# Gated recurrence: both directions of a level in one product, the decays of the keys and the decay products on GpSimd, the decays of the queries on VectorE

## The chip, the cores and the metric

The kernel runs on one core of a Trainium2 chip. The metric is the device time of one execution in microseconds (us). The core has a matrix engine (PE in the rows; PEld is its weight load), VectorE (DVE), ScalarE (ACT), GpSimd (POOL) and SyncE (SP, which issues the DMAs). Each engine takes its instructions in program order and waits on semaphores that the others raise.

## The reference, cut to what matters

The program is a stack of blocks (a pooling and gated recurrence mixer, attention, a state space layer, feed-forward layers) on 512 latent and 256 context positions of width 1024. The change touches the gated recurrence of the first block alone:

```python
HG_HEADS, HG_HEAD_DIM = 4, 128
def step(S, inp):                       # one chunk of positions
    qc, kc, vc, gc = inp
    b = jnp.cumsum(gc, axis=1)
    dec = jnp.exp(jnp.where(causal, b[:, :, None] - b[:, None, :], -jnp.inf))
    a = jnp.einsum('bthd,btshd->btsh', qc, dec * kc[:, None])
    o = jnp.einsum('btsh,bshe->bthe', a, vc) + jnp.einsum('bthd,bhde->bthe', qc * jnp.exp(b), S)
    S = jnp.exp(b_last)[..., None] * S + jnp.einsum('bshd,bshe->bhde', kc * jnp.exp(b_last[:, None] - b), vc)
    return S, o
# forward and backward in time, over context and latent positions:
y_lat = readout(o_lf + flip(o_lb), g_l, u_l)
y_ctx = readout(o_cf + flip(o_cb), g_c, u_c)
```

A query at position t meets a key at position s with the product of all gates f between them, in each of the 128 channels apart.

## The kernel before

The 768 positions (TA) are cut in six chunks (NCH) of 128 (CH). Instead of the exponentials of the reference, the kernel builds the 128x128 matrix of a chunk by doubling. At level l (0 to 6) a stretch of 2·half positions, half = 1, 2, 4 ... 64 (`LEVELS`), is two halves; the products between a query of one half and a key of the other are right at the moment at which the query holds the gates of its own half and the key the gates of its own. So a level is: TensorE multiplies the keys with the queries (`level`, in PSUM), then `step` multiplies one half of the queries and the other half of the keys, in place, by the gate product of the half (`prod`, which lies in `z` at level 0 and in `hg_t` after it), and the gate products themselves are multiplied in pairs (the "tree", 768 elements at level 0, 384, 192 ... 12 after it). Direction d = 0 runs forward, d = 1 backward; each has keys `hg_k` and queries `hg_q` of its own.

Before the change, TensorE makes two products for each chunk and level: all queries for d = 0 (L1684), and for d = 1 the first halves (L1687), written over that part of the result. VectorE does the rest of a level: for each direction a multiplication of 384 query elements (L1864) and of 384 key elements (L1865), between them the tree (L1869), and a predicated copy (`mask`, L1891) that takes what belongs to the level out of PSUM into `hg_a`. Levels 5 and 6 are taken by ScalarE (`block`, L1802 and L1803). The product of level -1, a position with itself (`diag`, L1746), is taken by VectorE (L1923).

The four heads follow each other; buffers of two heads exist. In the loop of head h the tail of head t = h - 1 is laid between the levels: the keys are transposed (`tail_k`, L1699), copied by ScalarE (`k_tok`, L1819), multiplied with the values (L1706), VectorE carries the state from chunk to chunk (`chain`, L1909), TensorE makes the output (`tail_o`, L1718 and L1720, three chunks after level 2, three after level 3), ScalarE squares it (L1836), TensorE sums it (L1736), ScalarE takes logarithm and exponential (L1838, L1839), VectorE scales (L1948), makes the first queries of the next head (`queries`, L1876), and gates the output (`gated`, L1881); ScalarE rounds it (`mix_hi`, L1845) and VectorE takes the rest (`rest`, L1885). After head 3 comes a tail alone, with two pooling results (`pool_hi` L1808, `pool_lo` L1895), and the next matrix product, whose first steps (`lead`, L556 to L558) fill gaps of it. That product's weights are split in two parts by GpSimd, which has no other work here: a TENSOR_SCALAR (L497) and a TENSOR_TENSOR (L501) for each chunk of weights. Its order is that of the program: the splits of this product stand behind those of the one before. All orders here are written out by hand; no scheduler moves anything.

## Time and profile before

| | us |
|---|---|
| median of 3 runs | 3226.78 (3225.2 to 3228.63) |
| profiled execution, whole | 3226.71 |
| profiled execution, its span | 3224.8 |
| PE busy in the span | 3139.6 (97%) |
| the recurrence, first product of head 0 to last key step of head 3 | 251.2 to 374.6 |
| its tail, until the next product runs alone | to about 402 |

The page gives the busy time of each engine over the whole span, in which this stage is one twenty-fifth. What the stage is bound by is read from the rows of the stage: how full an engine is there, what the chain that ended last runs through, and which engine waits for which.

### The profile page before, as it was taken

To read this page: it belongs to the slowest core of one execution; us is meant where nothing else is said; L and a number is where in the kernel's file an instruction comes from. 1 tells how busy PE (TensorE), PEld (TensorE's weight loads), DVE (VectorE), ACT (ScalarE), POOL (GpSimd) and SP (SyncE) were. 2 spreads that over 40 slices of the span, in tenths; PEclk is the share of its full clock that TensorE was granted. 3 is DMA by queue.
4 is the path that set the end of the run, shared out by engine and by line. 5 is a ranking of instruction groups with operands and counts; after the bars stand their busy time and mean duration, and the time that the engine had idled before them with its cause. 6 is when DMAs were issued, how large, how long until landed. Compare 5 with 4: busy or idle time off the path is not lost.

```text
span 3224.8 us, 41253 instructions
## 1 busy us (share of the span) xinstructions
PE 3139.6 (97%) x15768; PEld 2601.9 (81%) x15768; DVE 1606.6 (50%) x2482; ACT 915.7 (28%) x1665; POOL 1653.9 (51%) x880
## 2 busy tenths in 40 slices
PE   8999989999999999999999999999999999999998
PEld 4889877888999856788878888788888788888887
DVE  5887668722232864311147767535531466645521
ACT  3122221111353453111123355322211214722210
POOL 2440045665778404466655633466665563066664
PEclk9999999999999999999999999999999999999999
DMA  5540026642454201233222211223232222022331
GB/s 220 196 145 14 8 85 221 235 133 91 140 182 159 69 7 46 79 97 105 99 85 85 93 53 40 65 92 98 98 109 88 87 96 68 9 92 96 98 108 69
DMA packets 84554, 319.31 MB, mean 99 GB/s; under 512 B 9201, under 2 KB 10865, under 8 KB 83377
## 3 DMA queue, kind: packets, MB, share of 16 engines
q1 hardware_dynamic: 84400, 317.20, 29.6%
q8 instruction: 105, 1.72, 0.2%
q14 instruction: 49, 0.39, 0.0%
HBM read 315.06 MB, written 2.10 MB: 98 GB/s over the span
## 4 chain that ended last, share of the span: by engine, by line
PE 89%; DVE 6%; ACT 2%; issue 2%; POOL 1%; DMA 1%; SPq 0%; DVEq 0%; POOLq 0%; ACTq 0%
PE two L384 17%; PE two L385 17%; PE two L386 17%; PE two L529 7%; PE two L531 7%; PE two L530 7%; PE two L2304 1%; PE two L2284 1%; PE two L1684 1%; PE two L2892 1%; PE two L1687 1%; PE two L2894 1%; PE two L2427 1%; PE two L2893 1%; PE two L2452 1%
## 5 line engine op out<-in xcount | busy, mean ns | idle before, releaser
L384 PE MATMUL two<-h_hi,w_hi 128*128 128x512 f32 x2096 | 825.1, 394 | 4.4 <-DVE hid_lo L2005 3.4
L386 PE MATMUL two<-h_hi,w_lo 128*128 128x512 f32 x2096 | 816.7, 390 | 0.0
L385 PE MATMUL two<-h_lo,w_hi 128*128 128x512 f32 x2000 | 779.3, 390 | 0.0
L301 POOL TENSOR_TENSOR w_lo<-w_raw,w_hi 128x1024 fp32r<-128x1024 f32 x292 | 712.5, 2441 | 41.5 <-ACT w_hi L408 11.7
L295 POOL TENSOR_SCALAR w_hi<-w_raw 128x1024 fp32r<-128x1024 f32 x272 | 291.3, 1071 | 663.0 <-issue 323.8
L384 PEld LDWEIGHTS two<-h_hi,w_hi 128*128 128x128 f32 x2096 | 394.1, 188 | 91.1 <-issue 3.9
L386 PEld LDWEIGHTS two<-h_hi,w_lo 128*128 128x128 f32 x2096 | 393.9, 188 | 82.2
L385 PEld LDWEIGHTS two<-h_lo,w_hi 128*128 128x128 f32 x2000 | 376.1, 188 | 77.9 <-issue 1.4
L497 POOL TENSOR_SCALAR w_hi<-w_raw 128x1408 fp32r<-128x1408 f32 (+1 forms) x105 | 133.4, 1270 | 524.6 <-PE two L531 421.9
L501 POOL TENSOR_TENSOR w_lo<-w_raw,w_hi 128x1408 fp32r<-128x1408 f32 (+1 forms) x111 | 329.4, 2969 | 23.7 <-DVE zx L3164 8.9
L529 PE MATMUL two<-hid_hi,w_hi 128*128 128x512 f32 x704 | 274.2, 390 | 0.0
L531 PE MATMUL two<-hid_hi,w_lo 128*128 128x512 f32 x704 | 274.1, 389 | 0.0
L530 PE MATMUL two<-hid_lo,w_hi 128*128 128x512 f32 x704 | 274.0, 389 | 0.0
L2003 DVE TENSOR_TENSOR two<-wk,two 128x512 f32<-128x512 f32 (+1 forms) x66 | 40.0, 607 | 301.2 <-PE two L386 265.6
L3212 DVE SCALAR_TENSOR_TENSOR wk<-two,vec,wk 128x511 f32<-128x511 f32 (+1 forms) x176 | 131.9, 750 | 97.9 <-ACT wk L3190 85.1
L531 PEld LDWEIGHTS two<-hid_hi,w_lo 128*128 128x128 f32 x704 | 132.2, 188 | 27.5
L530 PEld LDWEIGHTS two<-hid_lo,w_hi 128*128 128x128 f32 x704 | 132.2, 188 | 27.4
L529 PEld LDWEIGHTS two<-hid_hi,w_hi 128*128 128x128 f32 x704 | 132.2, 188 | 27.3
L1112 DVE SCALAR_TENSOR_TENSOR ada_junk<-ada_raw,ada_c 128x1024 f32<-128x1024 f32 x64 | 109.1, 1757 | 18.2 <-DMA ada_raw<-ada 18.1
L3206 DVE TENSOR_TENSOR two<-two,rstd 128x512 f32<-128x512 f32 x88 | 61.2, 695 | 95.8 <-PE two L386 95.8
L3190 ACT ACTIVATE wk<-two,vec 128x512 f32<-128x512 f32 x88 | 60.7, 690 | 164.5 <-DVE two L3206 164.5
L1995 ACT CAST hid_hi<-two 128x512 fp32r<-128x512 f32 (+1 forms) x44 | 25.8, 587 | 267.1 <-DVE two L2003 267.1
(607 smaller groups left out, 5702.9 us busy)
## 6 DMA issues: line engine op xcount, KB each, us to landing
w_raw<-w_f0u SPq DMA_DIRECT2D x88, 512.0 KB, 3.5
row_raw<-ada SPq DMA_DIRECT2D x48, 512.0 KB, 5.2
w_raw<-w_ssm SPq DMA_DIRECT2D x48, 512.0 KB, 3.5
w_raw<-w_f0d SPq DMA_DIRECT2D x32, 704.0 KB, 4.1
w_raw<-w_f1u SPq DMA_DIRECT2D x44, 512.0 KB, 3.5
w_raw<-w_f2u SPq DMA_DIRECT2D x44, 512.0 KB, 3.5
w_raw<-w_f3u SPq DMA_DIRECT2D x44, 512.0 KB, 3.5
ada_raw<-ada SPq DMA_DIRECT2D x32, 512.0 KB, 3.6
```

The source lines that it names most:

```text
L295: nc.gpsimd.tensor_scalar(hi[:, 0:self.kt], w_raw[j][:, 0:self.kt], 1.0, 1.0, ALU.mult, ALU.mult).then_inc(hi_done, 1)
L301: nc.gpsimd.tensor_tensor(lo[:, 0:self.kt], w_raw[j][:, 0:self.kt], hi[:, 0:self.kt].bitcast(f32), ALU.subtract).then_inc(split_done, 1)
L384: nc.tensor.matmul(dst, w_h[:, k], hi, start=kk == 0, stop=False)
L385: nc.tensor.matmul(dst, w_h[:, k], lo, start=False, stop=False)
L386: last = nc.tensor.matmul(dst, w_l[:, k], hi, start=False, stop=kk == self.parts * self.kt - 1)
L497: nc.gpsimd.tensor_scalar(hi, raw, 1.0, 1.0, ALU.mult, ALU.mult).then_inc(hi_done, 1)
L501: nc.gpsimd.tensor_tensor(lo, raw, hi.bitcast(f32), ALU.subtract).then_inc(split_done, 1)
L529: nc.tensor.matmul(self.out(t), w_h[:, k], hi, start=kk == 0, stop=False)
L530: nc.tensor.matmul(self.out(t), w_h[:, k], lo, start=False, stop=False)
L531: last = nc.tensor.matmul(self.out(t), w_l[:, k], hi, start=False, stop=kk == self.parts * self.kt - 1)
L1112: nc.vector.scalar_tensor_tensor(self.bufs.junk[v][:], self.bufs.raw[j][:], 1.0, self.bufs.c[:, v], ALU.mult, ALU.mult, accum_out=mods[sel ...
L3212: nc.vector.scalar_tensor_tensor(wk[n][:, back:TL], g.out(n)[:, 0:TL - back], self.col(i, n, j), wk[n][:, back:TL], ALU.mult, ALU.add).the ...
```

## The change

The keys of both directions of a buffer now lie side by side (`hg_kk`), the queries too, with the directions exchanged (`hg_qq`), and `hg_t` has a buffer for each parity of the head.

ScalarE puts, for each level, the half of the keys of d = 0 and the half of d = 1 that count into one tile (`joined`, into `hg_kc`, two buffers). TensorE multiplies that with the fitting halves of the queries (`both`), in one product of 128 columns for each chunk; only level 0 of head 0 is still made in two. GpSimd multiplies the keys and makes the tree, VectorE only the queries and the masks. The diagonal is copied by ScalarE, whole, and what is not the diagonal is written over later.

```diff
+        hg_kc = [arena(f"hg_kc{i}", [P, TA], 3 * i * K) for i in range(2)]
+        hg_t = [arena(f"hg_t{b}", [P, 2, TA], (12 if b else 24) * K) for b in range(2)]
...
                 def level(h, l):
...
+                    else:
+                        pe.wait_ge(*upto(self.kc, 7 * h + l + 1))
+                        for c in range(NCH):
+                            last = nc.tensor.matmul(dst[:, c], hg_kc[(7 * h + l) % 2][:, c * CH:(c + 1) * CH], both(hg_qq[b][:, 0, c * CH:(c + 1) * CH], half, CH), start=True, stop=True)
+                    last.then_inc(self.in_ps[0], 1)
...
+            def pool(self, pool):
+                for h in range(HEADS):
+                    for l in range(7):
+                        n, t = TA // (2 * LEVELS[l]), self.prod(h, l)
+                        if l:
+                            pool.wait_ge(*self.tree_ready(h, l))
+                        else:
+                            pool.wait_ge(*upto(self.k_ready, 2 * h + 2))
+                            pool.wait_ge(*self.ready("diag", h))
+                            if h >= 2:
+                                pool.wait_ge(*upto(self.q_stepped, 7 * (h - 1)))
+                        if (h, l) == (0, 0):
+                            pool.wait_ge(*self.ready("level", 0, 0))
+                        pool.wait_ge(*upto(self.kc, 7 * h + l + 1))
+                        for d in range(2):
+                            k = hg_k[h % 2][d].rearrange("p (n s t) -> p n s t", s=2, t=LEVELS[l])[:, :, d]
+                            last = nc.gpsimd.tensor_tensor(k, k, t[:, d, :, 1 - d:2 - d].to_broadcast([P, n, LEVELS[l]]), ALU.mult)
+                        last.then_inc(self.k_stepped[0], 1)
+                        if l == 6 and h >= 2:
+                            pool.wait_ge(*upto(self.chained, h - 1))
+                        nxt = t_ends(h % 2) if l == 6 else self.prod(h, l + 1, flat=True)
+                        nc.gpsimd.tensor_tensor(nxt, t[:, :, :, 0], t[:, :, :, 1], ALU.mult).then_inc(self.tree[0], 1)
+
+            def joined(self, act, h, l):
+                if 7 * h + l >= 3:
+                    act.wait_ge(*self.ready("level", (7 * h + l - 2) // 7, (7 * h + l - 2) % 7))
+                if l:
+                    act.wait_ge(*upto(self.k_stepped, 7 * h + l))
+                    src, scale, bias = both(hg_kk[h % 2][:, 0], LEVELS[l], TA), 1.0, 0.0
+                else:
+                    src, scale, bias = both(z[:, 9 + 4 * h], 1, TA), -1.0, ones[:, 0:1]
+                dst = hg_kc[(7 * h + l) % 2][:, :].rearrange("p (n s t) -> p n s t", s=2, t=LEVELS[l])
+                nc.scalar.activation(dst, src, ACT.Identity, scale=scale, bias=bias).then_inc(self.kc[0], 1)
...
                 def step(h, l):
...
+                    if l:
+                        dve.wait_ge(*self.tree_ready(h, l))
+                    else:
+                        dve.wait_ge(*upto(self.q_ready, 2 * h + 2))
+                    dve.wait_ge(*self.ready("level", h, l))
                     for d in range(2):
...
-                        nc.vector.tensor_tensor(q[:, :, qs], q[:, :, qs], t[:, :, ks:ks + 1].to_broadcast([P, n, half]), ALU.mult)
-                        nc.vector.tensor_tensor(k[:, :, ks], k[:, :, ks], t[:, :, qs:qs + 1].to_broadcast([P, n, half]), ALU.mult).then_inc(self.stepped[0], 1)
...
+                        q = views(hg_q[h % 2][d], l)[:, :, 1 - d]
+                        last = nc.vector.tensor_tensor(q, q, t[:, d, :, d:d + 1].to_broadcast([P, n, LEVELS[l]]), ALU.mult)
+                    last.then_inc(self.q_stepped[0], 1)
```

On TensorE, levels 2 and 3 of head 0, before (`hg_stepped` counts the steps of VectorE, `hg_masked` the masks):

```order
L1684 MATMUL two<-hg_q_143,hg_k_147 128x128 [waits hg_stepped,hg_masked]
L1684 MATMUL two<-hg_q_143,hg_k_147 128x128 x5
L1687 MATMUL two<-hg_q_144,hg_k_148 128x16x4 [waits hg_stepped]
L1687 MATMUL two<-hg_q_144,hg_k_148 128x16x4 x5
L1684 MATMUL two<-hg_q_143,hg_k_147 128x128 [waits hg_stepped,hg_masked]
L1684 MATMUL two<-hg_q_143,hg_k_147 128x128 x5
```

The same place now:

```order
L1699 MATMUL two<-hg_qq_143,hg_kc_147 128x128 [waits hg_kc,hg_stepped,hg_masked]
L1699 MATMUL two<-hg_qq_143,hg_kc_147 128x128 x5
L1699 MATMUL two<-hg_qq_143,hg_kc_148 128x128 [waits hg_kc,hg_stepped,hg_masked]
L1699 MATMUL two<-hg_qq_143,hg_kc_148 128x128 x5
```

Twelve products of a level have become six, and they wait for ScalarE's tile too.

On GpSimd, where the recurrence begins, before; there are only the splits of weights:

```order
L295 TENSOR_SCALAR w_hi_54<-w_raw_52 128x1024 [waits raw_ready3,chunk_done]
L301 TENSOR_TENSOR w_lo_56<-w_raw_52,w_hi_54 128x1024 [waits hi_done]
L497 TENSOR_SCALAR w_hi_53<-w_raw_49 128x1024 [waits chunk_done,raw_ready0]
L501 TENSOR_TENSOR w_lo_55<-w_raw_49,w_hi_53 128x1024 [waits hi_done]
L497 TENSOR_SCALAR w_hi_54<-w_raw_50 128x1024 [waits chunk_done,raw_ready1]
L501 TENSOR_TENSOR w_lo_56<-w_raw_50,w_hi_54 128x1024 [waits hi_done]
```

The same engine now, at the end of head 3 (84 instructions of the recurrence stand between L301 above and L497):

```order
L1825 TENSOR_TENSOR hg_kk_146<-hg_kk_146,hg_t_150 128x6x64 [waits hg_kc,hg_tree]
L1825 TENSOR_TENSOR hg_kk_146<-hg_kk_146,hg_t_150 128x6x64
L1830 TENSOR_TENSOR small<-hg_t_150 128x12 [waits hg_chained]
L497 TENSOR_SCALAR w_hi_53<-w_raw_49 128x1024 [waits chunk_done,raw_ready0]
L501 TENSOR_TENSOR w_lo_55<-w_raw_49,w_hi_53 128x1024 [waits hi_done]
L497 TENSOR_SCALAR w_hi_54<-w_raw_50 128x1024 [waits chunk_done,raw_ready1]
L501 TENSOR_TENSOR w_lo_56<-w_raw_50,w_hi_54 128x1024 [waits hi_done]
L497 TENSOR_SCALAR third_hi<-w_raw_51 128x1024 [waits hg_o_ready,raw_ready2]
```

The first two splits of the next product have moved from ahead of the recurrence to behind it, where the third already was.

On ScalarE, head 1 from its fourth level on (`hg_half_read` now counts the key steps of GpSimd):

```order
L1842 ACTIVATE hg_kc_148<-hg_kk_146 128x768 [waits hg_half_read,hg_in_ps]
L1894 ACTIVATE z<-two 128x768 [waits hg_o_ready]
L1842 ACTIVATE hg_kc_147<-hg_kk_146 128x768 [waits hg_half_read,hg_in_ps,hg_o_sq]
L1899 ACTIVATE z<-two,epsv 128x768 [waits hg_in_ps]
L1900 ACTIVATE z<-z 128x768 [waits hg_sum_read]
L1842 ACTIVATE hg_kc_148<-hg_kk_146 128x768 [waits hg_half_read,hg_in_ps]
L1842 ACTIVATE hg_kc_147<-z,ones 128x768 [waits hg_in_ps]
```

The joined tiles of levels 5 and 6 stand behind the square and the logarithm of the head before, where there was nothing that a level waited for.

## Rows read from the trace of the kernel before

**Rows 1.** Windows: length, busy us of PE, PEld, DVE, ACT, POOL, granted clock

```profile
314.00:344.00 30.00, 29.10 (x245) 27.83 (x245) 26.71 (x53) 8.76 (x15) 0.00 (x0) 1.00 0.01 1
```

**Rows 2.** Chain that ended last, in time: start, us, what; head 0, head 1

```profile
268.62 0.57 DVE hg_q L1864
...
301.48 1.34 PE two L1684 x12
302.82 1.29 PE two L1687 x12
```

**Rows 3.** Timeline of PE: diagonal products of heads 0 to 3, then `tail_k`

```profile
251.21 2.84 PE L1746 MATMUL two<-z,hg_k 128*128 128x128 f32 x24
275.54 2.90 PE L1746 MATMUL two<-z,hg_k 128*128 128x128 f32 x24
306.80 2.90 PE L1746 MATMUL two<-z,hg_k 128*128 128x128 f32 x24
339.57 2.90 PE L1746 MATMUL two<-z,hg_k 128*128 128x128 f32 x24
373.72 0.74 PE L1699 MATMUL two<-ident,hg_k 128*128 128x128 f32 x5 [0.23 <-DVE hg_k L1865]
```

**Rows 4.** Groups by line, 254 to 392 us: busy us, mean ns | idle before

```profile
L1864 DVE TENSOR_TENSOR hg_q<-hg_q,hg_t 128x384 f32<-128x384 f32 x48 | 28.7, 598 | 8.2 <-PE two L1684 7.0 <-PE two L1687 0.3
L1865 DVE TENSOR_TENSOR hg_k<-hg_k,hg_t 128x384 f32<-128x384 f32 x48 | 26.5, 553 | 0.0
L1891 DVE COPY_PREDICATED hg_a<-hmask,two 128x768 f32<-128x768 uint32 x20 | 20.7, 1034 | 0.0
L1876 DVE TENSOR_TENSOR hg_q<-z 128x768 f32<-128x768 f32 x6 | 5.5, 952 | 0.0
L1792 ACT ACTIVATE hg_k<-z,ones 128x768 f32<-128x768 f32 x6 | 5.3, 930 | 0.0
```

**Rows 5.** GpSimd groups by form, whole span, and one instruction of the timeline

```profile
L301 POOL TENSOR_TENSOR x_lo<-w_raw,x_hi 128x1024 fp32r<-128x1024 f32 x22 | 52.7, 2407 | 8.6 <-ACT x_hi L408 8.5
L501 POOL TENSOR_TENSOR x_lo<-w_raw,x_hi 128x1408 fp32r<-128x1408 f32 x8 | 26.2, 3280 | 1.2 <-ACT x_hi L581 1.0
970.12 3.23 POOL L501 TENSOR_TENSOR w_lo<-w_raw,w_hi 128x1408 fp32r<-128x1408 f32 x1
```

**Rows 6.** Timelines of GpSimd and VectorE at 364 us and at 76 us

```profile
363.21 1.04 POOL L497 TENSOR_SCALAR third_hi<-w_raw 128x1024 fp32r<-128x1024 f32 x1 [108.18 <-PE two L1720]
364.33 2.35 POOL L501 TENSOR_TENSOR third_lo<-w_raw,third_hi 128x1024 fp32r<-128x1024 f32 x1
364.49 2.60 DVE L1864 TENSOR_TENSOR hg_q<-hg_q,hg_t 128x384 f32<-128x384 f32 x1 [0.54 <-PE two L1684]
76.42 1.54 POOL L295 TENSOR_SCALAR w_hi<-w_raw 128x1024 fp32r<-128x1024 f32 x1 [4.81 <-issue]
76.97 2.06 DVE L1112 SCALAR_TENSOR_TENSOR ada_junk<-ada_raw,ada_c 128x1024 f32<-128x1024 f32 x1
78.05 3.25 POOL L301 TENSOR_TENSOR w_lo<-w_raw,w_hi 128x1024 fp32r<-128x1024 f32 x1
```

**Rows 7.** Timelines of both at 2985 us; `two` lies in PSUM

```profile
2984.88 2.40 POOL L301 TENSOR_TENSOR w_lo<-w_raw,w_hi 128x1024 fp32r<-128x1024 f32 x1
2985.24 1.65 DVE L3212 SCALAR_TENSOR_TENSOR wk<-two,vec,wk 128x511 f32<-128x511 f32 x2 [0.96 <-ACT wk L3190]
```

**Rows 8.** Timeline of VectorE in head 1: the chain of states

```profile
288.34 2.53 DVE L1909 SCALAR_TENSOR_TENSOR h_st<-h_st,small,two 128x128 f32<-128x128 f32 x8
```

**Rows 9.** Timelines of VectorE and ScalarE in the tail

```profile
374.53 0.95 DVE L1881 TENSOR_TENSOR z<-z 128x768 f32<-128x768 f32 x1
375.52 0.83 ACT L1845 CAST mix_hi<-z 128x768 fp32r<-128x768 f32 x1 [1.04 <-DVE z L1881]
376.38 0.96 DVE L1885 TENSOR_TENSOR mix_lo<-z,mix_hi 128x768 fp32r<-128x768 f32 x1 [0.90 <-ACT mix_hi L1845]
378.50 1.94 DVE L1895 SCALAR_TENSOR_TENSOR mix_lo<-two,vec,mix_hi 128x768 fp32r<-128x768 f32 x2 [1.15 <-ACT mix_hi L1808]
```

More of the change, by code:

```diff
@@ L1567, in build, with both @@
         TAIL_POOL = {2: (0,), 3: (1,), 4: (2, 3)}
+        def both(v, half, n):
+            return bass.AP(v.tensor, v.offset, [list(v.ap[0]), [2 * half, n // (2 * half)], [TA + half, 2], [1, half]])
         class Hgrn(Phase):
@@ L1578, in __init__ @@
                 self.tree = cnt.take("hg_tree", 7 * n)
-                self.stepped, self.half_in = cnt.take("hg_stepped", 14 * n), cnt.take("hg_half_read", 7 * n)
+                self.q_stepped, self.k_stepped = cnt.take("hg_stepped", 7 * n), cnt.take("hg_half_read", 7 * n)
+                self.kc = cnt.take("hg_kc", 7 * n)
                 self.diag, self.masked, self.blocks = cnt.take("hg_diag", n), cnt.take("hg_masked", 5 * n), cnt.take("hg_blocks", 2 * n)
@@ L1674, in level @@
                     dst = open_slot("level", h, l)
[L1675 to L1688 removed]
+                    if l:
+                        pe.wait_ge(*upto(self.q_stepped, 7 * h + l))
+                    else:
+                        pe.wait_ge(*upto(self.q_ready, 2 * h + 2))
+                    if (h, l) == (0, 0):
+                        pe.wait_ge(*upto(self.k_ready, 2 * h + 2))
+                        first = lambda a: a.rearrange("p (n s t) -> p n s t", s=2, t=half)[:, :, 0]
+                        for c in range(NCH):
+                            k, q = hg_k[b][0][:, c * CH:(c + 1) * CH], hg_q[b][0][:, c * CH:(c + 1) * CH]
+                            nc.tensor.matmul(dst[:, c], k, q, start=True, stop=True)
+                        for c in range(NCH):
+                            k, q = hg_k[b][1][:, c * CH:(c + 1) * CH], hg_q[b][1][:, c * CH:(c + 1) * CH]
+                            last = nc.tensor.matmul(first(dst[:, c]), k, first(q), start=True, stop=True)
+                    else:
+                        pe.wait_ge(*upto(self.kc, 7 * h + l + 1))
+                        for c in range(NCH):
+                            last = nc.tensor.matmul(dst[:, c], hg_kc[(7 * h + l) % 2][:, c * CH:(c + 1) * CH], both(hg_qq[b][:, 0, c * CH:(c + 1) * CH], half, CH), start=True, stop=True)
+                    last.then_inc(self.in_ps[0], 1)
                 def turned(dst, src, n):
@@ L1696, in tail_k @@
                     dst = open_slot("k", t, d)
[L1697 removed]
+                    pe.wait_ge(*upto(self.k_stepped, 7 * t + 7))
                     for i, c in enumerate(self.order(d)[:-1]):
@@ L1811, in act @@
                 act.wait_ge(*self.gate)
+                act.sem_inc(self.kc[0], 1)
                 for h in range(HEADS + 1):
                     t = h - 1
+                    if h < HEADS:
+                        act.wait_ge(*self.ready("diag", h))
+                        nc.scalar.copy(hg_a[h % 2][:, :, :], self.chunks("diag", h)).then_inc(self.diag[0], 1)
+                        self.joined(act, h, 1)
                     if t >= 0:
@@ L1820, in act @@
                     if h < HEADS:
+                        self.joined(act, h, 2)
                         act.wait_ge(*self.ready("v", h))
@@ L1824, in act @@
                         nc.scalar.copy(v_tok[h % 2][:, :, :], self.chunks("v", h)).then_inc(self.v_read[0], 1)
+                        self.joined(act, h, 3)
                     else:
@@ L1832, in act @@
                             pool_hi(g)
+                        self.joined(act, h, 4)
+                    sq = z[:, 10 + 4 * t]
                     if t >= 0:
-                        sq = z[:, 10 + 4 * t]
                         act.wait_ge(*upto(self.o_ready, t + 1))
                         sig(nc.scalar, nc.scalar.activation(sq, self.slot("o", t)[:, 0:TA], ACT.Square), self.o_sq)
+                    if h < HEADS:
+                        self.joined(act, h, 5)
+                    if t >= 0:
                         act.wait_ge(*self.ready("sum", t))
@@ L1840, in act @@
                     if h < HEADS:
+                        self.joined(act, h, 6)
+                        if h + 1 < HEADS:
+                            self.joined(act, h + 1, 0)
                         block(h, 5)
@@ L1900, in chain @@
                         dve.wait_ge(*self.ready("kv", t, d))
-                    dve.wait_ge(*upto(self.tree, 7 * t + 7))
+                    dve.wait_ge(*self.tree_ready(t, 7))
                     if t >= 1:
```

51 lines of the change are left out of this document (14 added, 37 removed).

## The prediction

> **What bounds the kernel now.** I read first how full each engine is in this stage, then the chain that ended last, then the waits. In 30 us of the third head TensorE is busy 29.1, VectorE 26.7, ScalarE 8.8, GpSimd 0.0 [rows 1]. So the reader is to see two nearly full engines and two idle ones. The chain in time runs through VectorE's steps in head 0 (268.62) and through TensorE's products in head 1 (301.48, 302.82) [rows 2]: head 0 has no tail work of another head, and there VectorE sets the pace; from head 1 on TensorE does, with VectorE close behind. From the start of one diagonal product to the next it is 24.3, 31.3 and 32.8 us, and from the last one to the transposes of head 3's keys 34.2 [rows 3]. Before and after this stage TensorE runs one long product after another, so what the stage gains or loses goes to the total in full. TensorE's granted clock is 1.00 here, the 2.4 GHz level [rows 1], so no part of the time is the clock's.
>
> **What is taken away.** A level costs TensorE 1.34 us for its six full products and 1.29 for the six half ones [rows 2]: the half ones are not cheaper, and 27 of 28 levels lose one set, 27 x 1.3 = 35 us of TensorE. VectorE loses 56 key steps, 14 in a head, each 0.55 long and 0.47 from start to start, 6.6 us a head, and the tree and the diagonal, some 3 more. Were that all, the four heads would lose some 35 us.
>
> **What is added, and its price.** GpSimd gets 14 two-input instructions of 384 elements and 7 tree products a head. The trace has none so short. Its two-input instruction takes 2.41 us at 1024 elements and 3.28 at 1408 [rows 5], 2.27 ns an element, so 0.96 at 384; with the undisturbed 3.23 in place of 3.28 it is 1.02, the upper end. The lower end is 0.90, from the 2.27 that such an instruction of 1024 took once VectorE was out of its way (below). I take 0.96, and for the trees 1.8, 0.96, 0.5, 0.3 and 0.2 three times, 4.2 in all. So GpSimd has 13.4 + 4.2 = 17.6 us a head. ScalarE gets seven joined tiles, 0.93 each by its copy of 768 elements [rows 4], and the diagonal.
>
> **What they cost each other** is the term that decides. At 364.49 a query step of VectorE, with both inputs in SBUF, began 0.16 after a two-input instruction of GpSimd and took 2.60 in place of 0.56; it ended 0.41 after GpSimd's had (366.68) [rows 6]. The other way round, GpSimd's at 78.05 took 3.25 while VectorE's, itself held by the TENSOR_SCALAR of 76.42, ran until 79.03; it ended 2.27 after that [rows 6]. So the two don't share: whoever comes second stands still. Where one input of VectorE is in PSUM there is no such thing: two instructions beside GpSimd's took 1.65, as elsewhere [rows 7]. The masks and the chain read PSUM and go free; query steps, `queries`, `gated` and `rest` do not. This is also how the Trainium skill has it (SBUF — State Buffer, section Who interferes with whom): a VectorE instruction with two SBUF inputs blocks fully against one of GpSimd that reads SBUF, and the second to issue waits. By that rule the masks are free as well.
>
> **Head 0.** The two engines take turns. A level is 2 x 0.96 for the keys, 2 x 0.45 for the queries (0.41 held, 0.47 free) and the tree. ScalarE's tile (0.93 and two handovers of 0.1) hides behind queries and tree, 0.9 + 0.2 or more, and TensorE's 1.34 behind the next key steps. Seven levels: 13.4 + 6.3 + 4.2 = 23.9, and `queries` of head 1, 2 x 0.90 [rows 4], makes 25.7. It begins at 256.8, since GpSimd waits for all of level 0, so diagonal 1 is done at about 282.2 where it is now 278.4 (start 275.54, next product 2.9 on): **3.8 us lost**.
>
> **Head 1**, counted from the end of its diagonal. Keys, queries and the 1.8 tree of level 0 take turns until 5.1 (the last query steps of head 0 come between); level 1 is out at 6.6; keys and queries 1 and the tree until 8.8; mask, chain (2.53 and two copies of 0.25) [rows 8] from 9.75 to 12.8; first half of the output, some 1.8 as in the trace of before, to 14.7; level 3 to 16.1; second half, some 2.1, to 18.2. Then ScalarE's order matters: square to 19.1, and only now the tile of level 5 to 20.1, keys 5 (with queries 4) to 22.5, sum, logarithm and exponential to 22.8, tile of level 6 to 23.8, level 6 to 25.6, diagonal 2 to 28.4. Now it is 31.3: **2.9 gained**, at 310.6.
>
> **Heads 2 and 3.** `gated` and `rest` come in on the turns of levels 0 and 1, 0.95 each, and ScalarE's `mix_hi` stands ahead of its first tile: the chain ends at 14.75 in place of 12.8; a pooling product adds 1.3 behind it. Head 2: 28.4 + 1.95 + 1.3 = 31.6, now 32.8, **1.2 gained**. Head 3 to its last key step: 24.05 + 3.25 + 1.95 = 29.3; now it is 374.53 - 342.5 = 32.0: **2.7 gained**, at 371.5.
>
> **The tail** is where a moved step costs. The first two weight splits, before this ahead of the stage, stand behind the last key step now, and follow it at once. `gated` of head 2 begins at 374.53 today, right behind the last step, and everything of the tail hangs on it: `mix_hi` at 375.52, `rest` 376.38, the pooling rests at 378.50 to 380.4, then the chain and the next product's first steps [rows 9]. Now after the last key step VectorE has two query steps left, and between and behind them GpSimd puts its TENSOR_SCALAR (1.04) and the two-input one (2.35) [rows 6]: `gated` begins 4.4 after the last key step, not at once. **4.4 lost.** The splits themselves come in time: the first is done 4.5 after the last key step, and `lead` needs it 6 or more after.
>
> Sum: +3.8 - 2.9 - 1.2 - 2.7 + 4.4 = +1.4 on the profiled 3226.71, so 3228.1; the median of the three runs is the same within 0.1. At 0.90 an instruction head 0 is 1.3 shorter, the others some 0.5 each; at 1.02 the same the other way: 3225 to 3231.
>
> **A rule that bears on the price.** All inputs here step by 4 or 8 bytes; no row shows GpSimd at a step of 8. The Trainium skill (GPSIMD Engine Reference, section 7, Performance pitfalls for Q7 kernels) puts a surcharge of half on steps above 8 bytes and none at 8, so by it the sum stands.
>
> **The rivals.** (a) *Slower: strided or broadcast GpSimd instructions are dear.* The key steps have a broadcast input and short runs, the rows only long ones. VectorE shows no difference between levels (0.55 at all), which speaks against; that GpSimd has no row of it speaks for keeping it. At 1.3 us each, head 0 is 7 x 0.68 = 4.8 longer and each other head some 3: 3228 + 14 = 3242. It decides from about 1.1 us on, where the sum is past +6.5. (b) *Slower: the mask holds the port after all*, as it may read its output too; no row has a mask beside GpSimd. Five masks of 0.94 in head 0 and the two on the path in the others: 4.7 + 3 x 1.9 = 10: 3238. (c) *Faster: they overlap at this size*, so that the lock is felt only with long instructions. Then head 0 is 7 x 1.92 + 1.8 + 6 x 1.1 = 21.8, 3.9 less, the others 2 each less, and the tail keeps its 4.4: 3228 - 14 = 3214. Against it stands that the held VectorE instruction of rows 6 was itself one of 384. (d) *Faster: the lock holds, but TensorE's relief in heads 1 to 3 is worth more*, since the square and the output need not come in my order of turns: at 27 us a head instead of 28.4, 31.6 and 29.3 the sum is -7: 3220.
>
> **How the numbers follow.** Forecast 0.42, (a) 0.18, (b) 0.12, (c) 0.10, (d) 0.18. 0.2% is 6.5 us, about what a measurement of this kernel can tell from no change. The forecast's own spread of 3, and stalls that I haven't seen, put a fifth of it, 0.08, past +6.5: with (a) and (b) slower is 0.38. Of (d), 0.04 falls inside 6.5: with (c) faster is 0.24. The rest, 0.34 and 0.04, is same, 0.38. The range goes from 3216 to 3243, which leaves out most of (c) and the far side of (a).
>
> **What would show it.** Right: VectorE's query steps with a mean well over 0.6 us and some of them 1 to 2.8 long; GpSimd's key steps 0.9 to 1.4 with waits in them; TensorE with some 5 to 8 idle us in each head, waiting for VectorE's query steps; ScalarE's tiles 0.93; diagonals ending near 282, 311 and 342; in the tail a `gated` held for 2 us. Wrong: key steps above 1.1 undisturbed (a), masks over 1.1 (b), query steps of 0.56 beside GpSimd (c), a tail as long as before.

## The result

The changed kernel took 3235.8 us (median of 10 runs, 3230.0 to 3240.2), the kernel before 3227.7 beside it; the ratio is 1.0027, 95% interval 1.0019 to 1.0035. One of the ten executions of the kernel before took 5406.2 us, which the ratio leaves out; the other nine have a median of 3226.8. The change makes the kernel slower by some 9 us: inside the range, on the side of "slower by over 0.2%" (the interval reaches just below that), 8 us above the 3228.1 that was forecast. The profiled execution has a span of 3233.7 us against 3224.8.

The first view is TensorE's timeline: where the diagonal products of heads 0 to 3 begin, then the transposes behind head 3, and the last sum of squares, with which the stage ends (389.58 in the kernel before).

```profile
251.12 2.84 PE L1758 MATMUL two<-z,hg_kk 128*128 128x128 f32 x24
281.67 2.84 PE L1758 MATMUL two<-z,hg_kk 128*128 128x128 f32 x24
311.23 3.90 PE L1758 MATMUL two<-z,hg_kk 128*128 128x128 f32 x24
343.04 2.84 PE L1758 MATMUL two<-z,hg_kk 128*128 128x128 f32 x24
376.22 1.28 PE L1711 MATMUL two<-ident,hg_kk 128*128 128x128 f32 x10
397.09 1.10 PE L1748 MATMUL two<-z,ones 128*128 128x512 f32 x2
```

Beside [rows 3]: head 0 takes 30.6 us where it took 24.3, heads 1 to 3 take 29.6, 31.8 and 33.2 where they took 31.3, 32.8 and 34.2, and the tail 20.9 where it took 15.9. The whole is 146.0 for 138.4, 7.6 longer; of the 8.9 by which the span grew, 1.3 lie elsewhere. TensorE's work did go: between 250 and 400 us it was busy 144.8 us before and 114.9 now. Thirty us of products became thirty of waiting, and then some more.

The windows by head (columns as in [rows 1]) show the waiting and a thing that the kernel before had nowhere in the stage, a granted clock below 1:

```profile
254.00:284.00 30.00, 16.82 (x123) 15.69 (x122) 18.71 (x21) 12.14 (x18) 19.95 (x21) 0.89 0.00 1
284.00:314.00 30.00, 23.88 (x177) 22.29 (x176) 22.32 (x33) 15.50 (x23) 17.93 (x21) 0.94 0.00 1
314.00:344.00 30.00, 23.80 (x180) 21.44 (x179) 22.02 (x32) 15.83 (x23) 19.43 (x21) 1.00 0.00 1
344.00:374.00 30.00, 25.23 (x165) 22.37 (x164) 21.63 (x32) 12.26 (x17) 17.32 (x18) 0.89 0.00 1
374.00:392.00 18.00, 13.21 (x71) 11.13 (x72) 14.10 (x19) 6.10 (x12) 13.65 (x9) 0.91 0.28 88
```

The groups by line from 254 to 392 us (columns as in [rows 4]):

```profile
L1825 POOL TENSOR_TENSOR hg_kk<-hg_kk,hg_t 128x384 f32<-128x384 f32 x48 | 49.6, 1054 | 31.2 <-ACT hg_kc L1842 30.9
L1927 DVE TENSOR_TENSOR hg_qq<-hg_qq,hg_t 128x384 f32<-128x384 f32 x48 | 39.0, 853 | 23.4 <-PE two L1699 23.2
L1950 DVE COPY_PREDICATED hg_a<-hmask,two 128x768 f32<-128x768 uint32 x20 | 20.7, 1034 | 0.0
```

A query step has a mean of 853 ns where it had 598, a mask 1034 as before [rows 4]. Now one level of head 0, on four engines; L1825 are GpSimd's key steps, L1927 VectorE's query steps, L1842 ScalarE's joined tile, L1699 the product:

```profile
267.48 2.37 POOL L1825 TENSOR_TENSOR hg_kk<-hg_kk,hg_t 128x384 f32<-128x384 f32 x2 [0.61 <-ACT hg_kc L1842]
269.21 1.58 PE L1699 MATMUL two<-hg_qq,hg_kc 128*128 128x128 f32 x12 [1.91 <-DVE hg_qq L1927]
269.94 0.84 ACT L1842 ACTIVATE hg_kc<-hg_kk 128x768 f32<-128x768 f32 x1 [0.95 <-POOL hg_kk L1825]
270.90 1.68 DVE L1927 TENSOR_TENSOR hg_qq<-hg_qq,hg_t 128x384 f32<-128x384 f32 x2 [0.83 <-PE two L1699]
270.92 2.37 POOL L1825 TENSOR_TENSOR hg_kk<-hg_kk,hg_t 128x384 f32<-128x384 f32 x2 [0.77 <-ACT hg_kc L1842]
272.68 1.57 PE L1699 MATMUL two<-hg_qq,hg_kc 128*128 128x128 f32 x12 [1.89 <-DVE hg_qq L1927]
```

The level lasts 3.47 us (269.21 to 272.68; the next 3.45), and there are two loops in it. TensorE multiplies for 1.58, then VectorE's query pair takes 1.68, then TensorE goes on. GpSimd's key pair takes 2.37, then the tile 0.84, then GpSimd goes on. A port turn is the time in which one of the two holds the way to SBUF that they share. Both loops start their port turns at 270.9, hold each other up (undisturbed the pairs take 1.03 and 1.63 to 1.69), and then both stand idle at once (0.83 and 0.85, once VectorE's mask and GpSimd's tree are done), while the tile and the product are made. Two engines that could take turns go in step.

What put them in step here stands a little earlier. TensorE had nothing for 4.26 us, and the next product ran at 1.2 GHz:

```profile
260.85 2.90 PE L1699 MATMUL two<-hg_qq,hg_kc 128*128 128x128 f32 x12 [4.26 <-ACT hg_kc L1842]
```

The windows around it (the last but two of the figures is the granted clock):

```profile
257.00:261.00 4.00, 0.15 (x1) 0.18 (x2) 2.69 (x3) 0.92 (x1) 4.00 (x3) 0.73 0.00 0
261.00:264.50 3.50, 3.50 (x17) 3.50 (x18) 0.65 (x2) 0.84 (x1) 3.19 (x5) 0.50 0.00 0
```

The same product takes 1.68 at full clock (259.96 in e6_fill1). The Trainium skill (TensorE: Matmul & The Clock Gate, Part 1) says that "the default state is throttled, and activity releases the throttle"; a stage that is made emptier meets that rule, and the prediction had not used it.

It is not the only one. The diagonal product at 311.23 takes 3.90 for 2.84, level 1 of head 3 takes 2.88 for 1.68:

```profile
350.97 2.88 PE L1699 MATMUL two<-hg_qq,hg_kc 128*128 128x128 f32 x12 [1.93 <-DVE hg_qq L1927]
```

The tail, VectorE and then GpSimd; L1940 is `gated`, L1944 `rest`, L497 and L501 the splits of weights:

```profile
376.35 3.93 DVE L1927 TENSOR_TENSOR hg_qq<-hg_qq,hg_t 128x384 f32<-128x384 f32 x2 [0.85 <-PE two L1699]
380.20 1.78 DVE L1940 TENSOR_TENSOR z<-z 128x768 f32<-128x768 f32 x1
382.88 2.12 DVE L1944 TENSOR_TENSOR mix_lo<-z,mix_hi 128x768 fp32r<-128x768 f32 x1 [0.90 <-ACT mix_hi L1909]
...
376.21 1.04 POOL L497 TENSOR_SCALAR w_hi<-w_raw 128x1024 fp32r<-128x1024 f32 x1
377.34 2.53 POOL L501 TENSOR_TENSOR w_lo<-w_raw,w_hi 128x1024 fp32r<-128x1024 f32 x1
379.83 1.35 POOL L497 TENSOR_SCALAR w_hi<-w_raw 128x1024 fp32r<-128x1024 f32 x1
381.27 2.93 POOL L501 TENSOR_TENSOR w_lo<-w_raw,w_hi 128x1024 fp32r<-128x1024 f32 x1
```

Each of the three is held by a split: 3.93, 1.78 and 2.12 us where free they take 1.03, 0.95 and 0.96 ([rows 9] for the last two).

### The profile page after: what moved, and what is told of

Same layout as the page of the kernel before. It is cut to its first block, busy times and chain, and to the rows that moved or that the text cites. A ratio compares the mean times of both kernels' runs of the same rounds, so it can differ in the third digit from the quotient of the medians.

```text
span 3233.7 us, 40642 instructions
## 1 busy us (share of the span) xinstructions
PE 3119.4 (96%) x15444; PEld 2578.7 (80%) x15444; DVE 1586.8 (49%) x2394; ACT 941.5 (29%) x1696; POOL 1731.0 (54%) x964
## 3 DMA queue, kind: packets, MB, share of 16 engines
q8 instruction: 103, 1.69, 0.2%
## 4 chain that ended last, share of the span: by engine, by line
PE 89%; DVE 5%; ACT 2%; issue 2%; POOL 1%; DMA 1%; SPq 0%; DVEq 0%; POOLq 0%; ACTq 0%
PE two L384 17%; PE two L385 17%; PE two L386 17%; PE two L529 7%; PE two L530 7%; PE two L531 7%; PE two L2360 1%; PE two L2340 1%; PE two L1699 1%; PE two L2948 1%; PE two L2950 1%; PE two L2483 1%; PE two L2949 1%; PE two L2508 1%; PE two L2933 1%
## 5 line engine op out<-in xcount | busy, mean ns | idle before, releaser
L301 POOL TENSOR_TENSOR w_lo<-w_raw,w_hi 128x1024 fp32r<-128x1024 f32 x292 | 712.1, 2440 | 41.5 <-ACT w_hi L408 11.7
L497 POOL TENSOR_SCALAR w_hi<-w_raw 128x1408 fp32r<-128x1408 f32 (+1 forms) x105 | 133.7, 1273 | 502.8 <-PE two L531 423.6
L501 POOL TENSOR_TENSOR w_lo<-w_raw,w_hi 128x1408 fp32r<-128x1408 f32 (+1 forms) x111 | 329.9, 2973 | 23.7 <-DVE zx L3220 8.9
L529 PEld LDWEIGHTS two<-hid_hi,w_hi 128*128 128x128 f32 x704 | 132.2, 188 | 27.3
```

Of the source, the lines that this page charges most:

```text
L301: nc.gpsimd.tensor_tensor(lo[:, 0:self.kt], w_raw[j][:, 0:self.kt], hi[:, 0:self.kt].bitcast(f32), ALU.subtract).then_inc(split_done, 1)
L497: nc.gpsimd.tensor_scalar(hi, raw, 1.0, 1.0, ALU.mult, ALU.mult).then_inc(hi_done, 1)
L501: nc.gpsimd.tensor_tensor(lo, raw, hi.bitcast(f32), ALU.subtract).then_inc(split_done, 1)
L529: nc.tensor.matmul(self.out(t), w_h[:, k], hi, start=kk == 0, stop=False)
```

## The experiments

All stages are read as above: head 0 to 3 from one diagonal to the next (head 3 to the transposes), tail from the transposes to the last sum. "Clock" is TensorE's granted clock from 250 to 400 us of that execution. The kernel before, run again beside each group of kernels, had medians of 3226.5 to 3227.7.

| kernel | median us | ratio to before, 95% | heads 0, 1, 2, 3 | tail | stage | clock |
|---|---|---|---|---|---|---|
| before | 3227.7 | | 24.3, 31.3, 32.8, 34.2 | 15.9 | 138.4 | 1.00 |
| changed | 3235.8 | 1.0027 (1.0019 to 1.0035) | 30.6, 29.6, 31.8, 33.2 | 20.9 | 146.0 | 0.93 |
| e1_warm | 3235.2 | 1.0024 (1.0015 to 1.0034) | 27.3, 32.3, 34.2, 34.4 | 22.1 | 150.4 | 0.94 |
| e2_splits | 3234.0 | 1.0021 (1.0011 to 1.0030) | 30.3, 31.3, 33.4, 31.0 | 21.0 | 147.1 | 0.90 |
| e3_vector | 3223.7 | 0.9991 (0.9982 to 1.0001) | 26.0, 26.9, 31.9, 32.4 | 15.8 | 133.0 | 0.98 |
| e4_nokeys | 3219.1 (one run) | | 24.5, 28.0, 28.9, 27.3 | 22.3 | 131.1 | 0.94 |
| e5_act | 3233.0 | 1.0016 (1.0006 to 1.0026) | 30.3, 29.4, 33.0, 33.8 | 18.9 | 145.5 | 0.91 |
| e6_fill1 | 3231.3 | 1.0013 (1.0004 to 1.0023) | 26.6, 31.6, 33.0, 31.6 | 20.9 | 143.7 | 0.94 |
| e7_turns | 3225.9 | 0.9998 (0.9989 to 1.0008) | 27.6, 28.0, 32.4, 31.3 | 18.9 | 138.2 | 0.95 |
| e8_trees | 3227.5 | 0.9996 (0.9987 to 1.0006) | 30.6, 28.0, 30.0, 34.9 | 16.3 | 139.8 | 0.92 |
| e9_tail | 3230.2 | 1.0008 (0.9999 to 1.0018) | 30.3, 31.2, 33.4, 31.0 | 16.1 | 142.1 | 0.92 |
| e10_best | 3223.8 | 0.9987 (0.9978 to 0.9996) | 27.0, 28.0, 30.8, 32.6 | 15.9 | 134.2 | 0.99 |
| e11_early | 3221.9 | 0.9981 (0.9972 to 0.9990) | 27.0, 28.0, 31.3, 31.4 | 15.9 | 133.6 | 0.98 |
| e12_vecfill | 3222.5 | 0.9987 (0.9978 to 0.9996) | 25.1, 27.8, 31.9, 35.5 | 16.3 | 136.7 | 0.94 |

The stage is that of the one profiled execution, the median that of about ten; the two can differ by a few us (e1_warm, e10_best), and so can the stage and the time outside it.

**The four causes apart.** The first four runs take away one suspect each: the clock, the moved splits, GpSimd as a whole, and its key steps. e1_warm puts products that nobody reads into TensorE's gaps, in all heads:

```diff
+                FILL = {(0, 1): 18, (0, 2): 3, (0, 3): 7, (0, 4): 7, (0, 5): 7, (0, 6): 9}
...
+                    fill(FILL.get((h, l), {1: 6, 5: 2, 6: 6}.get(l, 0)), "level", h, l)
...
+                        fill(8 if t < HEADS - 1 else 0, "o", t)
```

> The changed kernel, with TensorE made busy in its gaps: products of the identity with itself, into a part of the PSUM slot of the coming product that nobody reads (18 ahead of level 1 of head 0, 3 to 9 ahead of its other levels, 6, 2 and 6 ahead of levels 1, 5 and 6 of the other heads, 8 ahead of the output). Theory (the clock): in the changed kernel TensorE's granted clock falls to the lower level after gaps (0.50 at 261 to 264.5, 0.66 to 0.76 in four more stretches), and level 1 of head 0 takes 2.90 us in place of 1.50, the diagonal of head 2 3.90 in place of 2.84. With the gaps filled the clock stays at 1.00 up to the tail, and 4 to 6 us come back: about 3230. Rival (the clock falls off the path, the time is set by the turns of VectorE and GpSimd alone): 3235 to 3237, or longer where a filler is late.

Head 0 fell from 30.6 to 27.3, with the clock at 1.00 there; the later heads grew, and the total stayed, 5 us above the theory. One of its fillers shows why: they keep up the clock only where they are run before it falls.

```profile
294.38 3.37 PE L1682 MATMUL two<-ident 128*128 128x128 f32 x16 [1.94 <-DVE h_st L1976]
297.55 0.63 PE L1738 MATMUL two<-hg_a,v_tok 128*128 128x128 f32 x2
```

These sixteen stood behind the wait (for the slot in PSUM) instead of in it, ran at half clock themselves, and held back the output by 3.2 us. So the medicine was tested in head 0 alone; in heads 1 to 3 this run says nothing on the clock.

e2_splits lets GpSimd do the first two splits of the next product ahead of the recurrence, as before the change:

```diff
             def pool(self, pool):
+                self.product.pool(pool, True)
                 for h in range(HEADS):
```

> The changed kernel with the first two weight splits of the next product back ahead of the recurrence on GpSimd. Theory (the moved splits hold the tail): the last two query steps (3.93 for the pair), gated (1.78) and rest (2.12) of the tail go back to 1.0, 0.95 and 0.95, and the way from the last key step to the end of the pooling rests from 10.8 to about 6.5: 4 to 5 us less, 3231. Rival (the tail is late for another reason, ScalarE's copies or the third split, which stays): under 1.5 us less, 3234 to 3236.

At most 1.8 us came back (the intervals overlap), and the tail kept its 21.0, so the theory as it was put failed. In the trace the third split now stands right behind the last key step, and the last query pair took 3.94 us, as long as before: a split holds the tail, but not only the two that had moved. e9_tail below finishes it.

Head 0 shows something else in this run:

```profile
260.91 2.90 PE L1699 MATMUL two<-hg_qq,hg_kc 128*128 128x128 f32 x12 [4.26 <-ACT hg_kc L1843]
265.79 2.90 PE L1699 MATMUL two<-hg_qq,hg_kc 128*128 128x128 f32 x12 [0.69 <-issue]
270.36 2.90 PE L1699 MATMUL two<-hg_qq,hg_kc 128*128 128x128 f32 x12 [1.67 <-issue]
```

Here levels 1, 2 and 3 all ran at 1.2 GHz (granted clock 0.77 from 254 to 284 us, where the changed kernel has 0.89). The levels behind them are 2.81 apart, not in step, and head 0 takes 30.3 all the same. e5_act and e9_tail look alike (0.77, three products of 2.90, head 0 30.3), though e5_act has the same orders in head 0 as the changed kernel. So the 30.3 to 30.6 us of head 0 come about in two ways, with a late level 1 ahead of both: in step at full clock, or out of step with two more slow products.

e3_vector keeps the joined product and gives keys and trees back to VectorE (`keys` makes both key steps of a level and the tree there):

```diff
-            def pool(self, pool):
...
+                    if h in range(HEADS):
+                        keys(h, l)
```

> The joined product kept, but all key steps and decay products on VectorE, in its own steps; GpSimd has no work of the recurrence, and the splits stand ahead of it again. Theory (the two engines hold each other up): VectorE then has 7 x 2.8 + 2.1 = 22 us of steps, trees and masks a head, 24 in head 0 with the next queries, 27 to 28.5 in the others, none of its instructions is held, the tail is as before the change: 3216 to 3221, faster than both kernels. Rival (the longer chain through ScalarE's tile is what costs): the joined tile stays on the path between key step and product, heads at 30 or more: 3233 to 3240.

```profile
L1905 DVE TENSOR_TENSOR hg_kk<-hg_kk,hg_t 128x384 f32<-128x384 f32 x48 | 26.6, 595 | 0.1
L1923 DVE TENSOR_TENSOR hg_qq<-hg_qq,hg_t 128x384 f32<-128x384 f32 x48 | 24.4, 549 | 3.4 <-PE two L1699 3.4
```

12 us faster than the changed kernel, though VectorE has 84 instructions more, and 3 faster than the kernel before, at the edge of its interval; the theory's range ended 3 lower. Without a neighbour a query step takes 549 ns, not 853. The rival, a dear chain through the joined tile, is out. The half of the change that joins the products is worth something; the half that moves work to GpSimd, as it stands, costs more than that.

e4_nokeys leaves GpSimd's 56 key steps out (the keys stay undecayed; all else runs):

```diff
-                        for d in range(2):
...
-                        last.then_inc(self.k_stepped[0], 1)
+                        pool.sem_inc(self.k_stepped[0], 1)
```

> The changed kernel without the 56 key steps of GpSimd (their semaphores are raised, the keys stay undecayed; the trees stay). Theory (holding): the query pairs of levels 2 to 6 of head 0 fall from 1.68 to about 1.0, and the distance of its levels from 3.46 us to 1.6 + 0.95 + 0.2 = 2.75; the stage is 12 to 18 us shorter, about 3219. Rival (the distance is set by semaphores and ScalarE's tile): the distance stays above 3.2.

```profile
268.66 1.58 PE L1699 MATMUL two<-hg_qq,hg_kc 128*128 128x128 f32 x12 [1.24 <-issue]
271.47 1.58 PE L1699 MATMUL two<-hg_qq,hg_kc 128*128 128x128 f32 x12 [1.24 <-issue]
```

From level 3 of head 0 on a level is 2.81 us with no key step at all: product, query pair, two handovers. This is the floor for the rest.

**Phase or clock.** e6_fill1 has fillers in one place only, ahead of level 1 of head 0; e7_turns has no filler, but one wait more:

```diff
+                    if (h, l) == (0, 1):
+                        for _ in range(18):
+                            nc.tensor.matmul(self.slot("level", h, l)[:, TA:TA + P], ident[:], ident[:], start=True, stop=True)
```

> The changed kernel with 18 filler products (36 passes) in one place only, ahead of level 1 of head 0, where TensorE had 4.26 us of nothing and then ran that level at half clock (2.90 in place of 1.6). Theory 1 (phase): the late level 1 makes the query steps late, so that from there on the query steps of one level and the key steps of the next start in the same moment, 3.46 us a level; with level 1 on time the two engines take turns by themselves, 2.9 a level, and the distance of the first two diagonals falls from 30.5 to 27.3 to 27.8 as it did with fillers everywhere; the total is 3 less, 3232 to 3233. Theory 2 (clock alone): only level 1 is shorter, by 1.3; the levels after it stay at 3.46, head 0 is 29.2 and the total 3234.5. In both, heads 1 to 3 stay at 30.5 to 31.8, since no filler stands there.

```diff
                         pool.wait_ge(*upto(self.kc, 7 * h + l + 1))
+                        if l:
+                            pool.wait_ge(*upto(self.q_stepped, 7 * h + l))
                         for d in range(2):
```

> The changed kernel with one wait more and nothing else: GpSimd's key steps of a level wait until VectorE has done the query steps of the level before. Theory (both engines start their turns in the same moment and hold each other, and then both stand idle in the same moment): the wait costs one turn once, and from then on the key steps of a level lie beside TensorE's product of that level: query pairs 1.03 to 1.15, key pairs 1.7 to 1.8, 2.9 us a level in place of 3.46, with the clock as it is; head 0 27.7 in place of 30.5, heads 1 to 3 0.5 to 1.5 shorter each: 3227 to 3232. Rival (the port or the chain of key step, tile and product is the bound anyway, 56 key steps and 56 query steps one after the other): an added wait only makes it longer, 3236 to 3245, with head 0 at 30.5 or above.

e6_fill1 took head 0 to 26.6, 4.0 less, of which the shorter level 1 is 1.2 (1.68 for 2.90). Its later levels had full clock in the changed kernel too; what changed is that from level 3 on they are 2.81 apart, the floor, key steps and all:

```profile
269.76 1.58 PE L1702 MATMUL two<-hg_qq,hg_kc 128*128 128x128 f32 x12 [1.23 <-DVE hg_qq L1930]
272.57 1.58 PE L1702 MATMUL two<-hg_qq,hg_kc 128*128 128x128 f32 x12 [1.24 <-DVE hg_qq L1930]
```

e7_turns did it from the other side. Its clock in head 0 is 0.89, as in the changed kernel, level 1 takes 2.90 there too and level 2 even 2.38, but from level 3 on the levels are 2.87 to 2.96 apart:

```profile
271.40 1.58 PE L1699 MATMUL two<-hg_qq,hg_kc 128*128 128x128 f32 x12 [1.39 <-DVE hg_qq L1929]
271.47 1.66 POOL L1827 TENSOR_TENSOR hg_kk<-hg_kk,hg_t 128x384 f32<-128x384 f32 x2 [0.58 <-DVE hg_qq L1929]
273.08 1.10 DVE L1929 TENSOR_TENSOR hg_qq<-hg_qq,hg_t 128x384 f32<-128x384 f32 x2 [0.83 <-PE two L1699]
274.28 1.58 PE L1699 MATMUL two<-hg_qq,hg_kc 128*128 128x128 f32 x12 [1.30 <-DVE hg_qq L1929]
274.35 1.63 POOL L1827 TENSOR_TENSOR hg_kk<-hg_kk,hg_t 128x384 f32<-128x384 f32 x2 [0.58 <-DVE hg_qq L1929]
```

The key pair (1.66) now lies beside the product (1.58), and the query pair behind both. An added wait, and nothing else, made the kernel 10 us faster, more than its theory had. That the engines went in step in head 0, and that this, not the port's capacity, cost some 3 us there, is shown by both runs. The other 5 us of the stage aren't taken apart. In e7_turns several products that ran at half clock in the changed kernel run at or near full clock (level 6 of head 1, 1.58 for 2.19; the diagonal of head 2, 2.84 for 3.90; level 1 of head 3, 1.82 for 2.88; the values of the tail, 2.50 for 3.83), and these differences alone add up to 4. Whether the turns keep up the clock, or the clock fell otherwise by chance, no run tells.

e5_act moves the joined tile of level 5 ahead of the square on ScalarE:

```diff
                         self.joined(act, h, 4)
+                        self.joined(act, h, 5)
...
-                    if h < HEADS:
-                        self.joined(act, h, 5)
```

> The changed kernel with one step of ScalarE's order moved: the joined tile of level 5 ahead of the square of the head before, not behind it. In the changed kernel GpSimd stands idle for 4.35 us (to 304.44) in head 1 and 7.17 us (to 366.98) in head 3 for that tile, and then its key steps of level 5 start in the same moment as the query steps of level 4, which take 1.67 in place of 1.03. Theory (the idle time itself is harmless, the collision is what costs): the key steps of level 5 are out of the way, the query steps of level 4 take 1.03, and heads 1 to 3 are 0.6 us shorter each: 3234 in all, hard to tell from 3235.8 by the total, plain in the trace. Rival (the wait for the tile is on the path): 2 to 4 us a head, 3226 to 3230. Second rival: level 6's tile still stands behind logarithm and exponential, so nothing moves: 3235.8.

The collision at level 4 is gone (query pairs 1.03 at 302.43 and 305.78), but the heads barely moved: 0.2 less in head 1, 1.2 and 0.6 more in the next two, where the theory had 0.6 less in each. The tail is 2.0 shorter: its last query pair starts just ahead of the first split (377.90 against 377.97) and takes 1.88, and the product with the values has full clock, 2.50 for 3.83; that this edit brought it about isn't shown. The total, 3233.0, lies near the theory's, but the heads don't bear it out; the rival, 2 to 4 us a head, is out.

**Trees alone.** e8_trees is e3_vector with only the trees on GpSimd, one string of seven at the head's start:

```diff
+                        else:
+                            pool.wait_ge(*self.tree_ready(h, l))
...
                         nc.gpsimd.tensor_tensor(nxt, t[:, :, :, 0], t[:, :, :, 1], ALU.mult).then_inc(self.tree[0], 1)
```

> Keys back on VectorE as in e3_vector, but the decay products (the tree) on GpSimd, run ahead as one string of seven at the head's start, and the first two splits where they were. A tree of one head costs VectorE 1.0 + 0.55 + 0.35 + 4 short ones, about 2.9 us. Theory (holding costs only where the two meet, and 4.2 us of GpSimd a head meet little): 1.5 to 2.5 us less in each head than e3_vector's 26.0, 26.9, 31.9 and 32.4, total 3214 to 3219. Rival (VectorE is held at the start of each head for as long as the string lasts, and gets its 2.9 back as waits): 3222 to 3226, same as e3_vector, with key and query steps of levels 0 and 1 at 1 us and more.

```profile
269.46 1.90 POOL L1825 TENSOR_TENSOR hg_t<-z 128x768 f32<-128x768 f32 x1 [7.93 <-ACT hg_kk L1804]
269.95 2.92 DVE L1939 TENSOR_TENSOR hg_qq<-hg_qq,hg_t 128x384 f32<-128x384 f32 x2
272.97 2.90 PE L1699 MATMUL two<-hg_qq,hg_kc 128*128 128x128 f32 x12 [3.12 <-DVE hg_qq L1939]
```

The theory fell: 3227.5, 4 above e3_vector and above the rival's 3222 to 3226 too. Head 1's string met head 0's query steps, the pair took 2.92, TensorE waited 3.12, and its next product ran at half clock. One collision of 1.9 us cost 3.2: its own length and the clock behind it.

**The tail.** e9_tail is e2_splits with the third split behind the `rest` of head 2:

```diff
+                pool.wait_ge(*upto(self.mix_lo, HEADS - 1))
```

> e2_splits with one wait more: GpSimd starts the third split of the next product only when VectorE has done the `rest` of head 2 in the tail. In e2_splits the third split alone stood behind the last key step, and there the last two query steps took 3.93 us together (from 377.33), as in the changed kernel. Theory (what of the tail was lost is this one collision, and putting two splits back did not remove it because the third one took their place): query pair 1.03, gated 0.94, and from the start of the transposes to the end of the pooling rests 7 to 7.8 us in place of 9.9 in e2_splits; the total 3230.5 to 3231.5 against its 3234.0. Rival (the splits are on the path, so a later split makes the next product wait): the tail is as long or longer, with TensorE waiting for GpSimd, 3234 to 3237.

```profile
376.96 1.03 DVE L1929 TENSOR_TENSOR hg_qq<-hg_qq,hg_t 128x384 f32<-128x384 f32 x2 [0.86 <-PE two L1699]
377.91 0.95 DVE L1942 TENSOR_TENSOR z<-z 128x768 f32<-128x768 f32 x1
380.81 1.04 POOL L497 TENSOR_SCALAR third_hi<-w_raw 128x1024 fp32r<-128x1024 f32 x1 [3.95 <-DVE mix_lo L1946]
```

The tail is 16.1, within 0.2 of the kernel before; the 5 us of the tail were collisions with splits and half clock behind them (the product with the values took 4.63 in e2_splits and 2.50 here). The next product isn't later for the later split.

**Together.** e10_best joins e7_turns, e6_fill1, e2_splits and e9_tail. e11_early also makes the level 0 tree of heads 2 and 3 a head earlier, while VectorE's chain reads PSUM:

```diff
+                        if l == 2 and 1 <= h < HEADS - 1:
+                            pool.wait_ge(*upto(f_ready, 2 * h + 4))
+                            t = self.prod(h + 1, 0)
+                            nc.gpsimd.tensor_tensor(self.prod(h + 1, 1, flat=True), t[:, :, :, 0], t[:, :, :, 1], ALU.mult).then_inc(self.tree[0], 1)
```

> All four remedies together: the turns of e7_turns, the fillers ahead of level 1 of head 0 of e6_fill1, the first two splits ahead, the third behind the `rest` of the tail. Theory (each takes away a stall of its own place): e7_turns' 3225.9, less 1.3 for level 1 of head 0 and 0.8 for level 2 at full clock, less 3 in the tail: 3220 to 3222, 0.15 to 0.25% below the kernel before. Rival (fillers and turns mend the same thing, and the clock takes the rest back in other places): 3224 to 3226.

> e10_best with one step moved: the tree product of level 0 (768 elements, 1.5 to 1.8 us of GpSimd) of heads 2 and 3 is made in head 1 and 2, behind level 2, where GpSimd waited 3.5 to 3.8 us while VectorE's chain of states read PSUM. In e7_turns it stood against the query steps of level 0, which took 3.02 together (311.50, 343.93) in place of 1.03. Theory: 1 to 1.8 us less in each of the two heads, query pair of level 0 1.1 to 2 us; total 2 to 3 below e10_best. Rival (the key steps of level 0, 2.83 from 309.54, hold the queries anyway, and level 1 waits for ScalarE's tile): same as e10_best within 1.

e10_best came out at 3223.8, between its theory and its rival; e11_early at 3221.9, 0.19% below the kernel before. The query pair of level 0 of head 2 takes 1.75 (310.75), not 3.02, but the stage is only 0.6 shorter; the key steps of level 0 (2.82 from 308.80) still hold the pair up. That the step itself is worth 2 us isn't shown; the intervals overlap. e12_vecfill is e3_vector with 14 fillers ahead of level 1 of head 0, and asks whether GpSimd is needed for that:

```diff
+                    if (h, l) == (0, 1):
+                        for _ in range(14):
...
```

> e3_vector (keys and trees on VectorE, GpSimd without any work of the recurrence, no wait of turns needed) with 14 filler products ahead of level 1 of head 0, where TensorE stood idle for 3.17 us and then ran that level at half clock (2.90 from 259.57). It asks whether GpSimd is worth anything here, beside e11_early. Theory (with the collisions gone the two divisions are near each other, since VectorE is 26 to 29 of 30 us busy here and GpSimd's version has a wait at each turn): level 1 is 1.3 us shorter, 3222 to 3223 in all, within 2 us of e11_early. Rival (GpSimd's part is a real relief): it stays above 3224.

3222.5, equal to e11_early within either's interval. With the collisions that were found mended, GpSimd's 84 instructions buy nothing that can be measured against VectorE alone. The profiled execution of e12_vecfill has a stage 3.7 longer than e3_vector's all the same: the filler took 0.9 from head 0, but in head 3 the last two levels ran at half clock (2.29 and 2.90 for 1.58), which they did not in e3_vector.

## Why the prediction came out as it did

- **"No part of the time is the clock's."** This failed. It was read off the kernel before, in whose stage TensorE was busy 29.1 of 30 us [rows 1], and carried over to a stage in which TensorE has a fifth less to do (144.8 to 114.9 us). The price in head 0 is 1.2 us directly (2.90 for 1.68); other slow products stand at 311.23 (3.90 for 2.84), 350.97 (2.88 for 1.68) and 384.22 (3.83 for 2.50).
- **Head 0: +3.8 forecast, +6.2 measured.** The step that failed is that the tile "hides behind queries and tree" and the product "behind the next key steps". Hiding needs the engines out of step, and behind the late level 1 they went in step: 3.46 us a level. In e7_turns, where they take turns, head 0 is 27.6, +3.3; with full clock too it is 27.0, +2.7 (e10_best). So the forecast described the good phase and missed that there is a bad one. Its own working, 256.8 + 25.7, gives 282.5 and not 282.2, which makes it +4.1.
- **Prices.** The port and who is held were right: query steps 853 ns on average, masks untouched, chain untouched. By the Trainium skill (SBUF — State Buffer, section Who interferes with whom) a VectorE instruction with at most one SBUF input, outside its two-port modes, doesn't contend; the masks' 1034 ns agree. A key step free of VectorE is no one price: 1.18 us at level 0, where every element is a hop of 8 bytes, 1.00 at level 1 (1.99 a pair at 261.25), 0.89 at level 2 (264.90 in e7_turns), 0.85 and less from level 3 on (1.69 a pair at 295.24). The mean is 0.91, near the 0.96 taken from [rows 5]; the upper end of the price, by its own working, is 1.04, not 1.02. The first two trees took 1.47 and 0.83 free, 0.3 and 0.1 less than taken, the others what was taken. Rival (a), dear strided steps, is so true of level 0, past its mark of 1.1, and of no other level; (b), masks held, and (c), overlap, are out. The rule by which the forecast's sum stood has no surcharge at a step of 8 bytes. Here the measurement decides: a key step of level 0 is 0.3 us dearer than one with long runs, though the trees read at that step too and took 0.83 for 384 elements.

```profile
284.65 2.32 POOL L1825 TENSOR_TENSOR hg_kk<-hg_kk,z 128x384 f32<-128x384 f32 x2 [4.43 <-issue]
286.61 2.51 DVE L1927 TENSOR_TENSOR hg_qq<-hg_qq,z 128x384 f32<-128x384 f32 x2 [3.29 <-PE two L1699]
```

- **Heads 1 to 3: −2.9, −1.2, −2.7 forecast; −1.7, −1.0, −1.0 measured** (the slow diagonal at 311.23 counts to head 2). The direction held, and the 5 to 8 idle us of TensorE in each of them nearly (6.1, 6.2, 4.8 in the windows; head 0 has 13.2). The size was off by the same collisions and by the slow products named above, which no run tells apart here; e7_turns has head 1 at 28.0, −3.3.
- **Tail: +4.4 forecast, +5.0 measured.** The mechanism was right, a held query pair and `gated`. `rest` was held too (2.12), by the second split, and the product with the values behind it took 3.83 (384.22), 2.50 in e7_turns, which is the clock again. Not foreseen: the third split would do the same alone.
- **The sum.** +1.4 forecast, +7.6 in the stage, +8.9 in the span. Of the gap of 6.2 in the stage, 2.4 are head 0's, 3.1 the three other heads', 0.6 the tail's. The result lies above the forecast's own 3225 to 3231, and inside the range only because the range was drawn for rivals (a) and (b); what made it slow is neither, so that was luck. "Slower" and "same" had the same chance, 0.38, so the side wasn't forecast either.

## What to carry to other kernels

Where two engines share a port and each also waits for a third between its turns, look at where in their loops they stand: in step, each turn is held and both idle at once. A wait that makes one of them start after the other's turn can pay more than it costs. Work taken off a full TensorE is worth its full time only while what is left keeps the clock, and a step moved to an idle engine also moves whatever is queued behind it onto somebody's port.
